# Rotary exchanges and five norm sums as two fp32r products each, in a decoder step

### What is the reference?

```python
def rmsnorm(x, g):
    xf = x.astype(jnp.float32)
    y = xf * lax.rsqrt(jnp.mean(xf * xf, axis=-1, keepdims=True) + EPS)
    return (y * g.astype(jnp.float32)).astype(x.dtype)

def rope(x, pos):
    ...
    x1, x2 = jnp.split(x.astype(jnp.float32), 2, axis=-1)
    return jnp.concatenate([x1 * cos - x2 * sin, x2 * cos + x1 * sin], axis=-1).astype(x.dtype)
...
    q = (cq @ w_uq).reshape(B, L, N_HEADS, QK_NOPE_DIM + QK_ROPE_DIM)
    q_nope, q_rope = q[..., :QK_NOPE_DIM], q[..., QK_NOPE_DIM:]
    q_rope = rope(q_rope, pos)
```

### What does the change do?

The five sums of squares of the norms ffn0, mix1, q, lat and ffn1 and the nine rotary exchanges (8 of queries, one of the key) are no longer one float32 product each. Their operand is split: ScalarE rounds it to fp32r, VectorE subtracts that to get the rest, and two fp32r products add up in PSUM. The exchange now comes before the multiplication with sine, which VectorE does on the exchanged values, in PSUM; then it subtracts that from the cosine product (the sign of sine has moved with the exchange). The exchange of a pair now stands after the next pair's first chunk, one at a time, and ScalarE and VectorE turn the queries pair by pair instead of two pairs at a time. The sums of mix0, v and the final norm stay float32.

```diff
+            def total_high(name):
+                q = NQ[name]
+                act.wait_ge(acc_done, ACC0[q] + NORMS[q][2])
+                act.wait_ge(sum_done, q)
+                act.activation(total_hi[:], acc, ACT.Copy).then_inc(total_hi_done, 1)
...
+            def total_low(name):
+                q = NQ[name]
+                dve.wait_ge(acc_done, ACC0[q] + NORMS[q][2])
+                dve.wait_ge(total_hi_done, SPLIT_SUMS.index(name) + 1)
+                dve.wait_ge(sum_done, q)
+                lo_of(total_lo[:], acc, total_hi[:]).then_inc(total_lo_done, 1)
...
             def queries(p, done):
+                wait_query(act, 3 * p)
+                if p > 1:
+                    act.wait_ge(rope_swap, p - 1)
+                act.activation(rhi[:, p % 2, :], ps[:, 0, 0:T], ACT.Copy).then_inc(rope_hi, 1)
                 for e in range(2):
                     x = 3 * p + 1 + e
+                    if e and p > 1:
+                        turned_queries(p - 1)
...
             def query_rope(p):
...
-                dve.tensor_tensor(tt[:, 1 + p % 2, :], ps[:, 0, 0:T], sinb, ALU.mult).then_inc(rope_sin, 1)
+                dve.wait_ge(rope_hi, p + 1)
                 dve.tensor_tensor(sq[:, p % 2, :], ps[:, 0, 0:T], cosb, ALU.mult).then_inc(rope_cos, 1)
+                lo_of(rlo[:, p % 2, :], ps[:, 0, 0:T], rhi[:, p % 2, :]).then_inc(rope_lo, 1)
...
             def query_turned(p):
+                dve.wait_ge(rope_swap, p + 1)
+                dve.tensor_tensor(turned_bank(p), turned_bank(p), sinb, ALU.mult).then_inc(rope_sin, 1)
                 dve.wait_ge(rope_cos, p + 1)
-                dve.wait_ge(rope_swap, p + 1)
-                dve.tensor_tensor(turned_bank(p), turned_bank(p), sq[:, p % 2, :], ALU.add).then_inc(qr_done, 1)
+                dve.wait_ge(rope_sin, p + 1)
+                dve.tensor_tensor(turned_bank(p), sq[:, p % 2, :], turned_bank(p), ALU.subtract).then_inc(qr_done, 1)
...
-            for g in range(1, PAIRS // 2):
-                query_turned(2 * g - 2)
-                query_turned(2 * g - 1)
-                query_rope(2 * g)
-                query_turned_low(2 * g - 2)
-                query_low(2 * g, 0)
-                query_turned_low(2 * g - 1)
-                query_low(2 * g, 1)
...
+            for p in range(2, PAIRS):
+                query_rope(p)
+                query_turned(p - 1)
+                query_low(p, 0)
+                query_turned_low(p - 1)
...
+                query_low(p, 1)
...
             def norm_sum(name):
...
+                n = SPLIT_SUMS.index(name) + 1
+                pe.wait_ge(total_hi_done, n)
+                pe.matmul(ps[:, 4, 0:T], ones_r[:], total_hi[:], start=True, stop=False)
+                pe.wait_ge(total_lo_done, n)
+                pe.matmul(ps[:, 4, 0:T], ones_r[:], total_lo[:], start=False, stop=True).then_inc(sum_done, 1)
...
             def query_swap(p):
...
-                pe.matmul(turned_bank(p), swap, tt[:, 1 + p % 2, :], start=True, stop=True).then_inc(rope_swap, 1)
+                pe.matmul(turned_bank(p), swap_r[:], rhi[:, p % 2, :], start=True, stop=False)
+                pe.matmul(turned_bank(p), swap_r[:], rlo[:, p % 2, :], start=False, stop=True).then_inc(rope_swap, 1)
 
             def queries(p):
                 for z in range(3):
                     query_chunk(p, z)
+                    if p and z == 0:
+                        query_swap(p - 1)
...
-            for p in range(2, PAIRS, 2):
-                query_swap(p - 2)
-                query_swap(p - 1)
+            for p in range(1, PAIRS):
                 queries(p)
-                queries(p + 1)
-            query_swap(PAIRS - 2)
             query_swap(PAIRS - 1)
```

More of the change, by code:

```diff
@@ L108, in build @@
         ident = sb("ident", [P, P])
-        ones = sb("ones", [P, P])
+        ones_r = sb("ones", [P, P], F32R)
+        ones = ones_r[:].bitcast(F32)
         work = sb("work", [P, 8, T])
@@ L178, in build @@
         krhi, krlo = krboth[:, 0], krboth[:, 1]
-        swap = work[:, 6, 0:P]
+        swap_r = sb("swap_r", [P, P], F32R)
+        rhi, rlo = xhi[:, 4:6, :], xlo[:, 4:6, :]
+        kphi, kplo = xhi[:, 6, :], xlo[:, 6, :]
+        total_hi = sb("total_hi", [P, T], F32R)
+        total_lo = sb("total_lo", [P, T], F32R)
+        SPLIT_SUMS = ("ffn0", "mix1", "q", "lat", "ffn1")
         halves = lambda x: x.rearrange("p (a k) -> p a k", a=2)
@@ L249, in build @@
             sem, ("sq_done", "acc_done", "sum_done", "root_done", "norm_step", "rms_ready"))
+        total_hi_done, total_lo_done = map(sem, ("total_hi_done", "total_lo_done"))
         xhi_done, xlo_done = map(sem, ("xhi_done", "xlo_done"))
@@ L258, in build @@
         silu_done, act_done, ahi_done, alo_done = map(sem, ("silu_done", "act_done", "ahi_done", "alo_done"))
-        swap_done, cqr_done, lat_done, cqs_done, cqhi_done, cqlo_done, krs_done, krsin_done, krswap_done, krsum_done, kr_done, krhi_done, krlo_done = map(
-            sem, ("swap_done", "cqr_done", "lat_done", "cqs_done", "cqhi_done", "cqlo_done", "krs_done", "krsin_done", "krswap_done", "krsum_done", "kr_done", "krhi_done",
+        swap_done, cqr_done, lat_done, cqs_done, cqhi_done, cqlo_done, krs_done, krswap_done, krsum_done, kr_done, krhi_done, krlo_done = map(
+            sem, ("swap_done", "cqr_done", "lat_done", "cqs_done", "cqhi_done", "cqlo_done", "krs_done", "krswap_done", "krsum_done", "kr_done", "krhi_done",
                   "krlo_done"))
@@ L264, in build @@
             sem, ("gqs_done", "c_done", "ct_done", "cthi_done", "ctlo_done", "zero_done"))
-        q_done, qnhi_done, qlow_done, rope_cos, rope_sin, rope_swap, qr_done, qrhi_done, qrlo_done = map(
-            sem, ("q_done", "qnhi_done", "qlow_done", "rope_cos", "rope_sin", "rope_swap", "qr_done", "qrhi_done", "qrlo_done"))
+        q_done, qnhi_done, qlow_done, rope_cos, rope_hi, rope_lo, rope_swap, rope_sin, qr_done, qrhi_done, qrlo_done = map(
+            sem, ("q_done", "qnhi_done", "qlow_done", "rope_cos", "rope_hi", "rope_lo", "rope_swap", "rope_sin", "qr_done", "qrhi_done", "qrlo_done"))
         qns_done, qrs_done, qsr_done, ql_done, qla_done, qlb_done, qlt_done, qsla_done, qslb_done = map(
@@ L423, in splits @@
                     one(c)
-            pool.memset(ones[:], 1.0).then_inc(const_done, 1)
+            pool.memset(ones, 1.0).then_inc(const_done, 1)
             pool.memset(eps[:], EPS).then_inc(const_done, 1)
@@ L452, in _ @@
             for z in range(4):
-                pool.tensor_copy(swap[:, 32 * z:32 * z + 32], ident[:, 32 * (z ^ 1):32 * (z ^ 1) + 32]).then_inc(swap_done, 1)
+                pool.tensor_copy(swap_r[:, 32 * z:32 * z + 32],
+                                 ident[:, 32 * (z ^ 1):32 * (z ^ 1) + 32]).then_inc(swap_done, 1)
             pool.wait_ge(sgu_in, 64)
@@ L507, in prepare @@
                 if name != "final":
-                    gained(name, at)
+                    gained(name, at, m == KD - 1)
                 else:
@@ L511, in prepare, with gained @@
                     act.activation(h[:, at, :], h[:, at, :], ACT.Copy, scale=gn[:, G[name], at, :]).then_inc(hg_done, 1)
-            def gained(name, at):
+            def total_high(name):
[3 more added lines that the diff above has]
+                act.activation(total_hi[:], acc, ACT.Copy).then_inc(total_hi_done, 1)
+            def gained(name, at, last=False):
                 act.activation(xhi[:, at, :], h[:, at, :], ACT.Copy,
                                scale=gn[:, G[name], at, :]).then_inc(xhi_done, 1)
+                if last:
+                    total_high(name)
                 if name == "mix1":
@@ L688, in _ @@
                 square(NQ["q"], d, ps[:, d, 0:T])
+            total_high("q")
             s0, n0 = STAGES["kv"]
@@ L702, in _ @@
             split(s0 + 2 + AHEAD)
+            total_high("lat")
+            act.wait_ge(krs_done, 1)
+            act.activation(kphi, ps[:, 3, 0:T], ACT.Copy).then_inc(krhi_done, 1)
             def splits_up_to(c, done):
@@ L733, in _ @@
             table(ACT.Exp)
-            for g in range(1, PAIRS // 2):
[L735 to L738, removed]
+            turned_queries(0)
+            for p in range(2, PAIRS):
+                done = queries(p, done)
+                if p == 4:
                     act.wait_ge(c_done, KL)
                     act.activation(cThi[:], ps[:, 6:8, 0:NP_], ACT.Copy).then_inc(cthi_done, 1)
-                done = queries(2 * g + 1, done)
-                if g == 2:
+                if p == 5:
                     act.activation(cT[:], ps[:, 6:8, 0:T], ACT.Copy).then_inc(ct_done, 1)
@@ L783, in sample_out @@
                 act.activation(os_[:, s, :], ps[:, 7, 0:LAT], ACT.Copy).then_inc(os_done, 1)
-            turned_queries(PAIRS - 2)
             keys_high(0)
@@ L850, in add_square @@
                     wait(dve, sum_done, q)
-                dve.tensor_tensor(total[:] if last else acc, acc, sq[:, m % 2, :], ALU.add).then_inc(acc_done, 1)
```

(71 more changed lines are left out.)

### Where does the old version spend its time?

One profiled execution on the slowest core, in us unless ns is written; L12 is line 12 of the kernel. 1 busy time (PEld: TensorE's weight loads), 2 busy tenths in 40 slices (PEclk: granted clock), 3 DMA queues, 4 the chain that ended last, 5 costly groups with the idle time before them and its releaser, 6 DMA issues.

```text
span 735.1 us, 16687 instructions
## 1 busy us (share of the span) xinstructions
PE 725.5 (99%) x6255; PEld 709.1 (96%) x6255; DVE 306.8 (42%) x777; ACT 408.4 (56%) x743; POOL 534.9 (73%) x252
## 2 busy tenths in 40 slices
PE   9999999999999999999999999999999999999995
PEld 8999999999999999999999888799999999999995
DVE  5446986233333222232488766753233333221002
ACT  7877555455444444555677576665554444444542
POOL 4895778869878888889868122149878878888891
PEclk9999999999999999999999999999999999999999
DMA  7864455656777755566576898326546555556641
GB/s 260 260 207 139 134 169 176 201 173 211 241 238 231 235 186 173 199 200 203 174 255 192 263 386 310 134 68 218 174 148 198 183 186 180 191 171 197 203 146 60
DMA packets 44842, 144.68 MB, mean 197 GB/s; under 512 B 5650, under 2 KB 6674, under 8 KB 44530
## 3 DMA queue, kind: packets, MB, share of 16 engines
q1 hardware_dynamic: 44498, 143.50, 59.3%
q0 software_dynamic: 144, 0.40, 0.1%
q10 hardware_dynamic: 144, 0.02, 0.0%
HBM read 142.42 MB, written 1.48 MB: 196 GB/s over the span
## 4 chain that ended last, share of the span: by engine, by line
PE 95%; DVE 2%; ACT 1%; DMA 1%; issue 0%; SPq 0%; DVEq 0%; ACTq 0%
PE ps L1373 29%; PE ps L1374 29%; PE ps L1375 29%; PE ps L1774 1%; PE ps L1750 1%; PE ps L1694 1%; DMA h<-xT 1%; PE ps L1503 1%; PE ps L1621 0%; PE ps L1754 0%; PE ps L1412 0%; PE ps L1680 0%; ACT whi L480 0%; DVE ps L851 0%; PE ps L1682 0%
## 5 line engine op out<-in xcount | busy, mean ns | idle before, releaser
L414 POOL TENSOR_TENSOR wlo<-raw,whi 128x1024 fp32r<-128x1024 f32 x221 | 527.1, 2409 | 182.5 <-ACT whi L480 182.4
L1373 PE MATMUL ps<-xhi,whi 128*128 128x264 f32 x1000 | 286.9, 287 | 0.0
L1374 PE MATMUL ps<-xlo,whi 128*128 128x264 f32 x1000 | 283.3, 283 | 0.0
L1375 PE MATMUL ps<-xhi,wlo 128*128 128x264 f32 x1000 | 283.2, 283 | 0.0
L480 ACT ACTIVATE whi<-raw 128x1024 fp32r<-128x1024 f32 x221 | 232.7, 1054 | 50.5 <-PE ps L1375 48.3
L1374 PEld LDWEIGHTS ps<-xlo,whi 128*128 128x128 f32 x1000 | 188.5, 189 | 0.2
L1373 PEld LDWEIGHTS ps<-xhi,whi 128*128 128x128 f32 x1000 | 188.3, 188 | 0.3
L1375 PEld LDWEIGHTS ps<-xhi,wlo 128*128 128x128 f32 x1000 | 187.6, 188 | 0.0
L1373 PE MATMUL ps<-ahi,whi 128*128 128x264 f32 x352 | 100.0, 284 | 0.0
L1375 PE MATMUL ps<-ahi,wlo 128*128 128x264 f32 x352 | 99.9, 284 | 0.0
L1374 PE MATMUL ps<-alo,whi 128*128 128x264 f32 x352 | 99.9, 284 | 0.0
(11 more groups left out here) (266 smaller groups left out, 1148.8 us busy)
## 6 DMA issues: line engine op xcount, KB each, us to landing
raw<-w_stream SPq DMA_DIRECT2D x221, 512.0 KB, 3.4
pg<-pages SPq DMA_DIRECT2D x64, 288.0 KB, 4.5
pg<-w_ukT SPq DMA_DIRECT2D x1, 2048.0 KB, 9.3
pg<-w_uv SPq DMA_DIRECT2D x1, 2048.0 KB, 10.0
h<-xT SPq DMA_DIRECT2D x4, 264.0 KB, 4.7
raw<-w_stream SPq DMA_DIRECT2D x4, 256.0 KB, 5.5
y_out<-raw SPq DMA_DIRECT2D x4, 198.0 KB, 2.3
wsraw<-wsT SPq DMA_DIRECT2D x1, 512.0 KB, 5.6
```

Of the source, the lines that this page charges most:

```text
L414: pool.tensor_tensor(wlo[:, c % RING, :], raw[:, c % RING, :], whi[:, c % RING, :].bitcast(F32), ALU.subtract).then_inc(lo_ready, 1)
L1373: pe.matmul(out, whi_, mhi, start=start, stop=False)
L1374: pe.matmul(out, whi_, mlo, start=False, stop=False)
L1375: return pe.matmul(out, wlo_, mhi, start=False, stop=stop)
```

### What were the times without the change?

| | |
|---|---|
| median of three runs | 736.03 us (735.76 to 736.8) |
| profiled execution, time | 736.79 us |
| profiled execution, span | 735.1 us |
| TensorE products, busy | 725.5 us (99%) |
| VectorE busy | 306.8 us (42%) |
| ScalarE busy | 408.4 us (56%) |
| GpSimd busy | 534.9 us (73%) |
| chain that ended last | TensorE 95%, VectorE 2%, ScalarE 1%, DMA 1% |

### Faster or slower?

Run time went up by 0.66%.

The changed kernel takes 741.54 us (median of six runs, 740.09 to 742.33) against 736.18 us for the kernel before in the same runs: a ratio of 1.0066, 95% interval 1.0055 to 1.0077. It is slower by some 5 us, though TensorE has less to do. The profiled execution took 741.53 us, its span is 739.8 us.

The account below looks back on a forecast made before the run. TensorE, busy throughout the query stage, was taken to set the end. From 736.0 us, 2.9 saved by cheaper products and 0.6 added for waits gave 733.7 us, range 732.6 to 736.4.

Parts of the forecast that it names:

- What the products cost TensorE: At 9 exchanges and 5 sums, two fp32r products (0.24 us) replace one of 0.45, giving back 0.21 us each, 2.9 in all.
- No wait at the ffn sums: At the ffn sums TensorE still has most of a chunk's products to do when the last square is added; no wait expected.
- I take off about 0.6 us for waits: In the query stage, waits of TensorE in the first and some later pairs were to cost about 0.6 us in total.
- The sum itself: Query stage, work per pair: TensorE about 3.5 us, VectorE about 3.0 plus 0.4, ScalarE 2.9 plus 0.4.
- In part paid back since turned queries no longer pile up ahead of the first scores: At the first scores, the end of the pile-up was to return part of the 0.6 us of waits; no size given.
- The other side: ScalarE and VectorE wait on each other; TensorE loses 0.6 us in each of 8 pairs, giving 738; slower had chance 0.15.

### Why was the prediction wrong?

The main cause of the slower time is the order that came with the split products: queries are exchanged and turned pair by pair, so that ScalarE and VectorE wait on each other in the middle pairs and the rest of the latents, which the first keys need, comes late. With every split product, rounding and rest of the change, but two pairs at a time as before, the kernel takes 736.69 us (1.0002 of the kernel before); in the new order it takes 741.54 (1.0066).

- **What the products cost TensorE: right.** The prediction reckoned that two fp32r products of 0.12 us replace a float32 product of 0.45, 0.21 us for each of 14. The changed kernel's trace shows 0.24 and 0.25 us. That this comes off the end was seen for the sums alone: with the exchanges left as they were, the kernel took 735.03 us, 1.3 less, where 1.05 was reckoned. The exchanges gave back no time in any order that was run. The Trainium skill, "FP8 and Floating Point Precision", TensorE Precision Notes, says that true FP32 takes four passes through the array; the trace is a little under that, 0.45 us beside 0.12, about 3.7 times.
- **No wait at the ffn sums: right.** With the sums alone split, and in the change too, no wait for a sum's rest shows in TensorE's list.
- **"I take off about 0.6 us for waits": the step that failed.** It was 7.4 us in the query stage: 2.1 in the wait for the latents' rest, 3.2 in the three middle pairs (4.38, 4.37 and 4.86 us, where TensorE has 3.48), most of the remainder in the first two and the last. The prediction added up what each engine has to do in a pair and found VectorE and ScalarE a little below TensorE's 3.5 us. A sum of busy time says nothing of a ring: rounding, cosine product, rest, multiply, subtract, turned queries, next part and weight split follow one another on two engines in turn, and one turn is 4.37 us, with VectorE 81% busy over the stage and ScalarE 78%. With VectorE's turning (multiply and subtract) put ahead of the cosine product and the rest, and nothing else changed, the middle pairs took 3.67, 3.91 and 3.50 us where they had taken 4.38, 4.37 and 4.86; with the weight split put behind the rounding, 4.21, 3.82 and 3.52. The sum itself was low too: 3.4 us of VectorE a pair was reckoned, and in that turn, with a step for the latents in it, VectorE's own work took 3.7. The Trainium skill, "PSUM — Partial Sum Buffer", Engine vs sequencer instructions, says that the queues of ScalarE and VectorE are strict FIFO; the trace agrees: the weight split and the next rounding stood behind a turned query for whose operand ScalarE idled 1.48 us.
- **"In part paid back since turned queries no longer pile up ahead of the first scores": outweighed.** In the kernel before, TensorE did not wait at the first scores, so there was nothing to pay back, and the latents' rest stood ahead of the pile on VectorE (it is made at 399.89 us, the first keys start at 400.62):

```profile
399.89 0.68 DVE L838 TENSOR_TENSOR cTlo<-ps,cThi 128x512 fp32r<-128x512 f32 x1
```

With everything split and two pairs at a time, the pile did cost 0.7 us at the first scores, and pair by pair it cost nothing there. But pair by pair the turned rest of the seventh pair came ahead of the latents' rest, and TensorE waited 2.1 us for that. Making the latents' rest earlier, on top of the swapped turning, took the kernel from 739.41 to 737.22 us and the wait away.

- **The other side: named, and priced too low.** The prediction's strongest way to a slower time was ScalarE and VectorE waiting on each other in every pair, 0.6 us each, 738 us, and slower had a chance of 0.15. That was the mechanism in the middle pairs. Over six pairs the loss was some 0.85 us each (26.0 us, where TensorE has 20.9), and the late latents' rest, which the prediction does not name, came on top.

What the order costs without any rounding of the queries' rotary parts was a surprise too: in the new order with the queries' exchanges in float32 the kernel took 738.31 us. There the middle pairs ran at TensorE's 3.70 us, so there was no ring, but the first two pairs (4.24 and 4.04) and the wait for the latents' rest (1.9) remained. And the added work is not free in any order: all split, two pairs at a time, is still about 1.2 us slower than the sums alone, though TensorE has nine cheaper exchanges, 1.9 us by the sum.

Left open: the waits of the first two pairs, about 2.0 us with the turning ahead of the rest (4.24 and 4.73 less 3.48 each), were not taken apart by a run. The trace shows VectorE in almost unbroken work there on the key, whose turning has one more step, and then behind a table load of ScalarE (1.28 us); that this is the cause is only argued. What keeps the split products with two pairs at a time from being faster than 736.69 us is open too; VectorE's 89% and ScalarE's 88% in the stage only suggest that it is the added work.

### What carries over to other kernels?

A product made cheaper on the busiest engine by giving work to two partners is judged by the longest chain that runs from one partner to the other and back within a step, in the order of their queues, not by the partners' busy shares; follow one whole turn through the timeline and add it up. When a change alters both the work and the order, try the new work in the old order: here the order was worth 4.7 us, and the split exchanges in the old order cost 1.2. And look at what the next stage's first product needs, and what was put ahead of it on the engine that makes it.

### What did the runs show of the hardware?

In the changed kernel two operations of VectorE of 264 columns, of which the second waits for the first, start 0.53 us apart (386.40 and 386.93 us, multiply and subtract on one bank; 0.53 or 0.54 in all eight pairs), independent ones of the same size 0.34 (386.06 and 386.40), although each is recorded with 0.42 to 0.44 us. So a dependent pair takes nearly 0.2 us more than an independent one, which the durations in the rows don't tell, and the change put one such pair into each turn of the ring.
